# Decay exponents from sums broadcast by DMA, and skip and state terms added by GpSimd

### Which function is being tuned?

```python
def ssd_chunked(x, dt, a, Bh, Ch, init):
    ...
    xd = (x * dt[..., None]).reshape(b, nc, CHUNK, h, p)
    A = jnp.transpose((dt * a).reshape(b, nc, CHUNK, h), (0, 3, 1, 2))
    ...
    A_cum = jnp.cumsum(A, axis=-1)
    scores = jnp.einsum("bclhn,bcshn->bhcls", Cc, Bc) * jnp.exp(segsum(A))
    y_diag = jnp.einsum("bhcls,bcshp->bclhp", scores, xd)
    decay_states = jnp.exp(A_cum[..., -1:] - A_cum)
    states = jnp.einsum("bclhn,bhcl,bclhp->bchpn", Bc, decay_states, xd)
    ...
    y_off = jnp.einsum("bclhn,bchpn,bhcl->bclhp", Cc, states, jnp.exp(A_cum))
    return (y_diag + y_off).reshape(b, L, h, p), final

# in ssd_direction, once forward and once on the flipped tokens
y = y + d_skip.astype(F32)[:, None] * xs.astype(F32)

# in trunk_layer
y = (y_f + y_b).reshape(b, L, D_SSD)
y = rmsnorm(y * jax.nn.silu(z.astype(F32)), ssd_norm_w)
u = pool_mixer(v, pool_w, pool_scale, grid)
mix = jnp.concatenate([y, u], axis=-1) @ w_out
x = x + gate1 * mix
```

### What does the change do?

- The sums per token are made once, in float32, by ten matmuls during the input projection, copied to SBUF and stored to DRAM. In each step a DMA issued by ScalarE loads the four rows of 128 sums of the two heads, broadcast to all 128 partitions (three buffers).
- The seven bfloat16 matmuls of a step, the split into three parts, and the bfloat16 constants go.
- The exponent of both directions is the smaller of two rows plus per-partition scalars: VectorE makes it with two scalar_tensor_tensor instructions of 128x128, ScalarE takes the exponential of two tiles of 128x128 with a bias.
- The factor dt, masked for each direction, is made by ScalarE (forward, two instructions) and VectorE (backward added, two instructions). GpSimd multiplies it by the product of B and C, and multiplies the result by the exponential (two instructions of 128x256).
- In a group, VectorE still multiplies the two state terms, but GpSimd makes the skip term and adds both state terms (three instructions of 128x512).
- z has two PSUM banks in place of one.

```diff
-WBUFS = 6
+WBUFS = 4
+RBUFS = 3
...
@@ TensorE @@
+                    for j in range(NJ):
+                        for d, tri in ((0, trif), (1, trib)):
+                            o = psb[1][64:96, d * P:(d + 1) * P] if j == 0 else \
+                                psb[1][32 * d:32 * d + 32, (j - 1) * P:j * P]
+                            mm = pe.matmul(o, a_[:, j * 32:(j + 1) * 32], tri, start=True, stop=True)
+                    mm.then_inc(s_tab, 1)
...
-            def exponents(i):
-                ...
-                pe.matmul(o[:, :], idb[:, :], MASK4, start=True, stop=False, skip_group_check=True)
-                ...
             def diagonal(i):
...
                 if jg >= 3:
-                    pe.wait_ge(s_yp, jg)
+                    pe.wait_ge(s_yr, jg - 2)
...
-            for i in range(NS + 3):
-                if i < NS:
-                    exponents(i)
...
+            for i in range(NS):
+                if i % 4 < 3 and i // 4 + 1 < 2 * NJ:
+                    project_z(i // 4 + 1, (range(0, 3), range(3, 6), range(6, 8))[i % 4])
...
+                diagonal(i)
+                if i % 4 == 0 and i >= 8:
+                    from_states(i // 4)
+                if i % 4 == 1 and i >= 4:
+                    turn_y(i // 4 - 1)
...
@@ ScalarE @@
+            def load_rows(i):
+                j, hh = pair(i)
+                act.dma_start(rbufs[i % RBUFS].rearrange("p h d t -> p (h d t)"),
+                              sums_dram[j, hh // 2].rearrange("h d t -> (h d t)").unsqueeze(0).to_broadcast([P, 4 * P])).then_inc(
+                    s_r[i % RBUFS], 16)
...
+            def mask_forward(i):
+                j, hh = pair(i)
+                if i >= WBUFS:
+                    act.wait_ge(s_w, i - WBUFS + 1)
+                for q in range(2):
+                    c = j * 32 + hh + q
+                    ins = act.activation(kbuf(i)[:, q, :], trif, ACT.Copy, scale=dt_[:, c:c + 1])
+                ins.then_inc(s_k1, 1)
...
             def exps(i):
-                j, hh = i // HG, 2 * (i % HG)
-                act.wait_ge(s_e, i + 1)
-                if i >= WBUFS:
-                    act.wait_ge(s_dg, i - WBUFS + 1)
-                act.activation(wbuf(i)[:, :, :, :], psb[4 + i % 2][:, :].rearrange("p (h d t) -> p h d t", h=2, d=2),
-                               ACT.Exp).then_inc(s_ex, 1)
+                j, hh = pair(i)
+                act.wait_ge(s_min, i + 1)
+                if i + RBUFS < NJ * HG:
+                    load_rows(i + RBUFS)
+                for q in range(2):
+                    c = j * 32 + hh + q
+                    ins = act.activation(wbuf(i)[:, q, :], wbuf(i)[:, q, :], ACT.Exp, bias=ncum[:, c:c + 1])
+                ins.then_inc(s_ex, 1)
...
@@ GpSimd @@
+            def masked_scores(i):
+                j, hh = pair(i)
+                if i == 0:
+                    pool.wait_ge(s_gs, 3)
+                pool.wait_ge(s_k2, i + 1)
+                pool.tensor_tensor(kbuf(i), kbuf(i), gT[:, j, hh // HG, :].unsqueeze(1).to_broadcast([P, 2, P]),
+                                   ALU.mult).then_inc(s_kg, 1)
+
+            def sum_outputs(jg):
+
+                j, g = jg // 2, jg % 2
+                if jg >= 1:
+                    pool.wait_ge(s_yc, jg)
+                ins = scaled(yt[0], xs[:, j, g * 512:(g + 1) * 512], dsum[:, g * HG:(g + 1) * HG])
+                if j:
+                    step(ins)
+                    pool.wait_ge(s_yr, jg - 1)
+                    step(pool.tensor_tensor(yt[0], yt[0], yt[1], ALU.add))
+                    y4 = yt[0].rearrange("p (k t) -> p k t", k=4)
+                    ins = pool.tensor_tensor(y4, y4, yt_back, ALU.add)
+                ins.then_inc(s_yp, 1)
+
+            masked_scores(0)
             for i in range(NJ * HG):
-                j, hh = i // HG, 2 * (i % HG)
+                if i + 1 < NJ * HG:
+                    masked_scores(i + 1)
+                pool.wait_ge(s_kg, i + 1)
                 pool.wait_ge(s_ex, i + 1)
-                dt_h = dt_[:, j * 32:(j + 1) * 32].rearrange("p (d h) -> p h d", d=2)[:, hh:hh + 2, :]
-                pool.tensor_tensor(wbuf(i)[:, :, :, :], wbuf(i)[:, :, :, :],
-                                   dt_h.unsqueeze(3).to_broadcast([P, 2, 2, P]), ALU.mult).then_inc(s_wd, 1)
+                pool.tensor_tensor(wbuf(i), wbuf(i), kbuf(i), ALU.mult).then_inc(s_w, 1)
+                if i % 4 == 3:
+                    sum_outputs(i // 4)
...
@@ VectorE @@
-            for d in range(2):
-                dve.wait_ge(s_tab, d + 1)
-                ... (the split of the sums into three bfloat16 parts)
...
-            def decay_scores(i):
-                ...
+            def mask_both(i):
+                j, hh = pair(i)
+                dve.wait_ge(s_k1, i + 1)
+                for q in range(2):
+                    c = j * 32 + H + hh + q
+                    ins = stt(kbuf(i)[:, q, :], trib, dt_[:, c:c + 1], kbuf(i)[:, q, :], ALU.mult, ALU.add)
+                ins.then_inc(s_k2, 1)
+
+            def exponents(i):
+                j, hh = pair(i)
                 if i == 0:
-                    dve.wait_ge(s_gs, 3)
...
+                    dve.wait_ge(s_fms, 1)
+                dve.wait_ge(s_r[i % RBUFS], 16 * (i // RBUFS + 1))
+                if i >= WBUFS:
+                    dve.wait_ge(s_dg, i - WBUFS + 1)
+                r = rbufs[i % RBUFS]
+                for q in range(2):
+                    ins = stt(wbuf(i)[:, q, :], r[:, q, 1, :], fms[:, j, hh + q:hh + q + 1], r[:, q, 0, :],
+                              ALU.add, ALU.min)
+                ins.then_inc(s_min, 1)
...
             def begin_outputs(jg):
...
+                if j == 0:
+                    return
+                dve.wait_ge(s_off, jg - 1)
+                dve.wait_ge(s_yp, jg)
+                if jg == 2:
+                    dve.wait_ge(s_sout, 32)
+                tt(heads(yt[1]), heads(psb[2][:, :]), per_head(ecum[:, c:c + HG]), ALU.mult)
+                tt(yt_back.rearrange("p k (a d) -> p k a d", d=HD),
+                   psb[3][:, :].rearrange("p (k a d) -> p k a d", k=4, d=HD),
+                   ecum[:, c + H:c + H + HG].rearrange("p (k a) -> p k a", k=4).unsqueeze(3).to_broadcast([P, 4, 2, HD]),
+                   ALU.mult).then_inc(s_yr, 1)
...
+            mask_both(0)
             silu_z(0)
             for i in range(NJ * HG):
...
-                decay_scores(i)
+                exponents(i)
+                if i + 1 < NJ * HG:
+                    mask_both(i + 1)
```

More of the change, by code:

```diff
@@ L83, in __call__, with trunk_kernel @@
         self.eng.wait_ge(self.sem, self.n)
-def trunk_kernel(nc, consts, bconsts, vecs, rows, inv, fnorm, x, states0, w_ring, w_late, b_late, w_dt,
+def trunk_kernel(nc, consts, vecs, rows, inv, fnorm, x, states0, w_ring, w_late, b_late, w_dt,
                  w_pool, w_router, w_exp, y_out, s_out):
@@ L99, in trunk_kernel @@
         slot_out = nc.dram_tensor("slot_out", [SLOTS - P, D], F32).ap()
+        sums_dram = nc.dram_tensor("decay_sums_by_pair", [NJ, HG, 2, 2, P], F32).ap()
         ring = sb("ring", [P, RING, CHUNK])
@@ L166, in trunk_kernel @@
         gT_pw = zf[:, 0:2048].rearrange("p (g k m) -> p g k m", g=4, k=2)
-        bcst = uf[:, 2 * D:2 * D + B_ALL]
-        tabT = [bf_[0:96, d * 320:(d + 1) * 320].bitcast(BF16) for d in range(2)]
+        tabr = ex[0:96, 2600:3112]
         yt = [bf_[:, 640:1152], ex[:, 11776:12288]]
-        wbufs = [ex[:, 8192 + i * 512:8192 + (i + 1) * 512].rearrange("p (h d t) -> p h d t", h=2, d=2)
-                 for i in range(WBUFS)]
+        yt_back = yT[:, 0:4, 4 * P:5 * P]
+        rbufs = [r.rearrange("p (h d t) -> p h d t", h=2, d=2)
+                 for r in (ex[:, 8192:8704], ex[:, 8704:9216], bf_[:, 0:512])]
+        kbufs = [ex[:, 9216 + i * 256:9216 + (i + 1) * 256].rearrange("p (h t) -> p h t", h=2) for i in range(WBUFS)]
+        wbufs = [ex[:, 10240 + i * 256:10240 + (i + 1) * 256].rearrange("p (h t) -> p h t", h=2) for i in range(WBUFS)]
+        fms = sc0[:, 0:NJ * H].rearrange("p (j h) -> p j h", h=H)
         sout = [zf[:, 2048 + d * D:2048 + (d + 1) * D] for d in range(2)]
-        split_r = [ex[0:32, 8192 + i * TOK:8192 + (i + 1) * TOK] for i in range(2)]
-        mid = zf[0:32, 4096:4416].bitcast(BF16)
         zbuf = [btf[:, 0:512], btf[:, 512:1024], ex[:, 11264:11776]]
@@ L182, in trunk_kernel, with pair, kbuf, z_bank @@
         zero_f = ex[:, 3900:3900 + D]
-        MASK4 = maskb[:, :, :].unsqueeze(1).to_broadcast([P, 2, 2, P])
+        def pair(i):
+            return i // HG, 2 * (i % HG)
         def wbuf(i):
             return wbufs[i % WBUFS]
+        def kbuf(i):
+            return kbufs[i % WBUFS]
+        def z_bank(jg):
+            return psb[6 - 2 * (jg % 2)]
         def out_bank(j, hf_, c):
@@ L254, in trunk_kernel @@
         s_tab = sem("decay_tables_summed")
-        s_tabs = sem("decay_tables_split")
+        s_tabc = sem("decay_tables_on_chip")
```

(128 more changed lines are left out.)

20 lines of the change are left out of this document (2 added, 18 removed).

### What does the profiler show before the change?

One profiled execution on the slowest core, in us unless ns is written; L12 is line 12 of the kernel. 1 busy time (PEld: TensorE's weight loads), 2 busy tenths in 40 slices (PEclk: granted clock), 3 DMA queues, 4 the chain that ended last, 5 costly groups with the idle time before them and its releaser, 6 DMA issues.

```text
span 1047.1 us, 13807 instructions
## 1 busy us (share of the span) xinstructions
PE 934.5 (89%) x5470; PEld 631.0 (60%) x5470; DVE 360.0 (34%) x620; ACT 168.9 (16%) x350; POOL 217.9 (21%) x256
## 2 busy tenths in 40 slices
PE   2899999998999999999999449999999999999910
PEld 2565655555545555544444348887888877888800
DVE  2330016446755998733225431110111111111128
ACT  5111012112322222200001200010101111000123
POOL 0189996001422333200000000000000000000053
PEclk9989999999999999999999659999999999999965
DMA  8914657323100002840000418989999999999552
GB/s 356 416 81 161 243 216 285 123 81 121 41 1 1 1 1 81 356 189 20 21 20 21 160 41 305 340 327 333 330 326 351 331 327 333 320 347 326 193 215 106
DMA packets 34451, 205.32 MB, mean 196 GB/s; under 512 B 3760, under 2 KB 6384, under 8 KB 16496
## 3 DMA queue, kind: packets, MB, share of 16 engines
q1 hardware_dynamic: 22896, 169.08, 43.7%
q0 software_dynamic: 5472, 20.45, 5.2%
q10 hardware_dynamic: 6048, 15.30, 3.7%
HBM read 184.86 MB, written 19.96 MB: 196 GB/s over the span
## 4 chain that ended last, share of the span: by engine, by line
PE 60%; DVE 10%; issue 2%; DMA 1%; POOL 1%; ACT 1%; ACTq 0%; POOLq 0%; DVEq 0%
PE bank L815 23%; PE bank L711 13%; PE bank L827 11%; PE bank L575 6%; PE bank L800 2%; DVE ex L1355 1%; PE bank L613 1%; DVE xs L1408 1%; DVE ex L1632 1%; PE bank L764 1%; POOL ex L1167 1%; DVE ex L1371 1%; PE bank L677 1%; DVE uT L1649 1%; DMA ex<-slot_out,ri 1%
## 5 line engine op out<-in xcount | busy, mean ns | idle before, releaser
L815 PEld LDWEIGHTS bank<-yT,ex 128*128 128x128 f32 x2176 | 247.0, 193 | 9.0 <-issue 9.0
L815 PE MATMUL bank<-yT,ex 128*128 128x128 f32 x2176 | 247.2, 276 | 1.0 <-DVE yT L1610 1.0
L503 PE MATMUL bank<-hT,ring 128*128 128x512 f32 (+1 forms) x640 | 179.9, 440 | 2.4 <-DMA ring<-w_ring 2.4
L503 PEld LDWEIGHTS bank<-hT,ring 128*128 128x128 f32 x640 | 96.6, 194 | 73.7 <-issue 70.8
L827 PE MATMUL bank<-ex,yT 128*128 128x512 f32 x272 | 120.9, 597 | 0.0
L1617 DVE TENSOR_TENSOR yT<-yT,bank 128x128 f32<-128x128 f32 x68 | 19.6, 288 | 222.8 <-ACT yT L1029 222.8
L827 PEld LDWEIGHTS bank<-ex,yT 128*128 128x128 f32 x272 | 50.3, 190 | 57.8 <-issue 56.9
L575 PE MATMUL bank<-ring,hT 128*128 128x512 f32 x160 | 76.8, 615 | 4.5 <-DVE ex L1379 2.2
L1176 POOL DMA_INDIRECT yT<-h_dram,idx x17 | 17.3, 1017 | 261.7 <-PE bank L800 261.7
L711 PE MATMUL bank<-ring,yT 128*128 128x512 f32 x160 | 70.2, 593 | 0.8 <-DVE yT L1417 0.8
L1167 POOL TENSOR_TENSOR ex<-ex,dts 128x512 f32<-128x512 f32 x40 | 44.3, 1106 | 101.5 <-ACT ex L958 101.4
(11 more groups left out here) (260 smaller groups left out, 955.2 us busy)
## 6 DMA issues: line engine op xcount, KB each, us to landing
ex<-w_exp SPq DMA_DIRECT2D x102, 1024.0 KB, 6.7
ring<-w_ring SPq DMA_DIRECT2D x13, 2048.0 KB, 12.3
yT<-w_late SPq DMA_DIRECT2D x16, 1024.0 KB, 6.4
slot_out<-yT ACTq DMA_DIRECT2D x17, 512.0 KB, 8.7
slot_out<-ex POOLq DMA_DIRECT2D x9, 512.0 KB, 12.9
ex<-x SPq DMA_DIRECT2D x5, 512.0 KB, 7.7
xs<-x SPq DMA_DIRECT2D x5, 512.0 KB, 13.5
y_out<-uT SPq DMA_DIRECT2D x5, 512.0 KB, 2.6
```

Source lines behind the costliest of these rows:

```text
L503: mm = pe.matmul(o, w[:, k, (f % 4) * P:(f % 4 + 1) * P], hT[:, k, lo:hi], start=(k == 0), stop=(k == KT - 1))
L815: mm = pe.matmul(psb[c % 2][:, a * P:(a + 1) * P], w[:, a, k, :], xgT[:, k, :], start=(k == 0), stop=(k == KT - 1))
```

### What were the times without the change?

| what | value |
|---|---|
| time, median of 3 runs | 1046.53 us (1046.01 to 1047.34) |
| profiled execution, its own time | 1048.91 us |
| its span in the trace | 1047.1 us |
| TensorE busy, whole span | 934.5 us (89%) |
| VectorE busy | 360.0 us (34%) |
| ScalarE busy | 168.9 us (16%) |
| GpSimd busy | 217.9 us (21%) |
| from 380 to 420 us, all of it scan loop: TensorE / VectorE / ScalarE / GpSimd busy | 39.30 / 34.03 / 9.89 / 12.77 us of 40.00, granted clock 1.00, DMA share 0.14 |

### Did it help?

Slower: a run takes 2.8% more time than it did.

The changed kernel takes 1077.07 us (median, 1073.23 to 1078.29) against 1046.93 us for the kernel before beside it (1046.01 to 1047.72): a ratio of 1.0282, with a 95% interval of 1.0255 to 1.0309. It is 30 us slower, and outside the predicted range.

A forecast was written before the change was run, and what follows sets the result against it. TensorE bound the loop; dropping its exponent matmuls would save 26 us, almost all lost to VectorE and GpSimd sharing SBUF, which bind next. The loop would end about 2 us earlier: 1045 us, range 1031 to 1059.

The forecast's parts named there:

- 13 to 14.3 us a group: Scan loop: GpSimd's 9.0 us plus VectorE's 4 to 5.3 us a group, adding up instead of overlapping, against 13.92 before.
- the longer chain: Start of the scan loop: the longer chain's start was to cost some 2 us.
- 9.0: GpSimd's time per group in us: eight multiplies of 128x256, 5.3, and three of 128x512, 3.7.
- the sharing: Scan loop: VectorE and GpSimd work from SBUF adds up instead of overlapping; almost all of the 26 us lost to it.
- TensorE's 11.3 us a group: Scan loop: TensorE's group without the exponent matmuls, 13.92 - 4 x 0.66 us; ten groups would save 26 us.
- The way that the prediction named to the slower side: GpSimd's three output sums hold the next step's multiply; 1.2 us more idle a group, loop grows about 9 us, to 1056.

### Why was the prediction wrong?

It said 1045 us, 1031 to 1059, from one sum: TensorE loses the exponents, and the time that VectorE and GpSimd need at SBUF, 13 to 14.3 us a group, takes their place.

- **The main cause of the loss.** The gating of the next group's z stands in VectorE's order ahead of the exponents of this group's last step, and in the changed kernel TensorE does z right ahead of the diagonals, no longer three steps early. Each group VectorE therefore stops until z is done (47.5 us in all, 5.4 in the kernel before), the chain of tanh, gating, exponents, exponential and GpSimd's multiply runs behind it with nothing beside it, and TensorE idles 37.0 us for it. With the tanh and the gating moved two steps back and nothing else changed, the kernel took 1033.47 us instead of 1077.07; with TensorE's z three steps early again and VectorE's order untouched, 1037.63 us. Two edits at the two ends of the same wait each give more than the 30 us back. Both kernels keep the rest of the change, the broadcast by DMA, the fewer buffers and GpSimd's sums, so none of these by itself makes the loss.
- **The step that failed** is the one from the sum of work to the time of a group: the prediction took both engines to be able to run ahead and priced the longer chain once, at 2 us for its start. The seven exponent matmuls had gone together with the three steps of lead in which they were issued, and that lead was what had hidden the wait for z; in the kernel before TensorE waited only 3.9 us for the gatings. So a group took 17.1 us and not 13 to 14.3.
- **The clock** was not in the sum. At times TensorE fell to its lower level behind a wait, 1.2 GHz of 2.4, and the granted clock in most of the loop was 0.76 to 0.83, where it had been 0.91 to 1.00; right behind a wait of 3.63 us it was 0.50. The z products behind the first group took 82.3 us for 142 halves of a product against 69.7 for 144, and with the diagonals and the rest this comes to about 22 us. That closes the balance: -26.4 for the exponents, +33.1 for waits (37.0 against 3.9), +22 for the clock, together +29, where the loop's end moved by 28. Kept busy with 49.8 us of useless matmuls TensorE stayed at the full clock, and the time did not move (1076.38 us). The slow products, some 2.5 us a group, stood for the most part where TensorE would otherwise have waited again: GpSimd's multiply for the next group's first diagonal was done at 385.67 us, and at the full clock TensorE would have been ready for it at about 383.6 (an estimate; it started that diagonal at 385.90). So the clock is a consequence of the waits, and with GpSimd's work as it is no cure by itself.
- **The sum itself was about right, for another kernel.** With the gating moved back a group took 12.89 us, just under 13 to 14.3, with VectorE full at 19.7 of 20 us. That it came out so near is in part luck: GpSimd was busy 15.5 of 20 us, some 10 us a group and not 9.0, and four instructions of VectorE a group that read PSUM, where TensorE's results lie, 0.7 us each (the two state multiplies, the sum with the diagonal term, the scaling of the transposed output), were not in the sum. But the sharing is real: with GpSimd's instructions cut to a few columns VectorE's 128x128 instructions fell from 624 to 349 ns and a group to 10.6 to 10.8 us. The Trainium skill, "SBUF — State Buffer", section "SBUF: two separate sides", says that a VectorE instruction with two SBUF inputs and a GpSimd instruction that reads SBUF exclude each other for the length of the whole instruction. The trace agrees: two of VectorE's that take 0.61 us together took 2.77 while GpSimd did its sums. In the changed kernel's own order taking it away gained nothing: with GpSimd's work cut in the same way there, the last diagonal started at 467.41 us instead of 465.93.
- **TensorE's 11.3 us a group** was a little high: 10.6 to 10.8 where it alone was full.
- **The way that the prediction named to the slower side**, GpSimd's sums holding the next multiply back, is not the main cause: with the sums back on VectorE the kernel took 1077.28 us. The hold itself exists (the multiply at 384.90 us stands behind the three sums), but the slow z products of TensorE take as long, and so it hardly shows.
- **Open:** what a group of the changed kernel would take at the full clock without added work; it was not measured. With GpSimd's work cut a group still took 17.1 us: TensorE's wait fell from 3.63 to 3.08 us, and the z products behind it slowed from 4.89 to 5.43 us, so the clock took back what the chain had gained. At the full clock that kernel's group would be about 14 us, by an estimate from its rows.

### What carries over to other kernels?

When work is taken off the engine that leads, look at what else was issued in the steps of lead that go with it: a wait that costs nothing three steps early stops an in-order engine when its producer stands right ahead of the consumer. Before adding up busy times per round, go through each engine's order once and mark the instructions that wait for the slow engine; place them behind the work that the slow engine needs next. Waits of TensorE, here 3.6 us once a group, should be priced with the clock that they cost: 37 us of waiting went with some 22 us of slower matmuls. Ask then what stands behind the slow matmuls: here it was another engine's work, and filler that kept the clock full gained nothing.

### What did the runs show of the hardware?

The lower clock hides an improvement: with a shorter chain TensorE waited 8 us less in the loop and did its z products at 759 ns instead of 722, and the group stayed at 17.1 us. And 49.8 us of added matmuls on constants were free in this loop, since they took the place of waits (25.6 us) and of slow clocks (24 us).

Broadcasting four rows of 128 sums to 128 partitions by a DMA in every step, three steps ahead, was nearly free: in the changed kernel VectorE waited 3.1 us for it in forty steps. Issuing each took ScalarE 0.33 us.
